# Attention taken in double steps of two tiles, one bank for two score tiles and one for two output tiles

### What does this kernel compute?

```python
for g, (window, dilation) in enumerate(((128, 1), (512, 4), (2048, 16))):
    o_g, lse_g = dilated_window_attention(q[:, :, g], k[:, :, g], v[:, :, g], window, dilation)
...
def dilated_window_attention(q, k, v, window, dilation):
    ...
    scores = jnp.einsum('bnqchd,bnkchd->bnchqk', qb, kb) * (hd ** -0.5)
    scores = jnp.where(valid[None, :, None, None], scores, -jnp.inf)
    m = jnp.max(scores, axis=-1, keepdims=True)
    e = jnp.exp(scores - m)
    den = jnp.sum(e, axis=-1)
    o = jnp.einsum('bnchqk,bnkchd->bnqchd', e, vb)
    ...
```

### What was edited?

Two steps are joined into one behind every twelfth block, from block 96. TensorE then forms the scores of two tiles, in the two halves of bank 5, and after them the outputs of two tiles, in two quarters of bank 7. Its four waits (q and k arrived, maximum taken, probabilities arrived, output copied) are made once for the pair. VectorE waits for both scores before it takes the first maximum, and still handles the tiles one after the other. ScalarE copies both outputs with one instruction of 256 columns instead of two of 128. The number of matmuls, their shapes and the transfers stay as they are, and so do the permutations on GpSimd.

```diff
--- before.py
+++ after.py
@@ -93,8 +93,8 @@
 LAG_QK, LAG_ET, LAG_PV = 4, 5, 8
 PAIRS = TILES // 2
 STEPS = TILES + LAG_PV
-FIRST_STEP, STEP_BLOCKS = 90, 6
-STEP_AT = {FIRST_STEP + STEP_BLOCKS * A: A for A in range(STEPS)}
+FIRST_STEP, PAIR_BLOCKS = 96, 12
+STEPS_AT = {FIRST_STEP + PAIR_BLOCKS * a: (2 * a, 2 * a + 1) for a in range(STEPS // 2)}
 
 
 def main_order():
@@ -103,8 +103,7 @@
     for K in range(1, KD * (SLOTS_Q + len(Z_MAIN)) + 1):
         if K % KD == 0:
             order.append(("slot", K // KD - 1))
-        if K in STEP_AT:
-            order.append(("step", STEP_AT[K]))
+        order += [("step", A) for A in STEPS_AT.get(K, ())]
     return order
 
 
@@ -920,12 +919,11 @@
                 g = A - LAG_PV
                 if 0 <= g < TILES:
                     pair, b = divmod(g, 2)
-                    act.wait_ge(pv_done, g + 1)
-                    if pair >= 2 and b == 0:
-                        act.wait_ge(o_out[pair % 2], 16 * (pair // 2))
-                    nc.scalar.activation(o_buf[:, pair % 2, b * P:(b + 1) * P], bank[7][:, 0:P],
-                                         ACT.Copy).then_inc(ot_done, 1)
                     if b:
+                        act.wait_ge(pv_done, g + 1)
+                        if pair >= 2:
+                            act.wait_ge(o_out[pair % 2], 16 * (pair // 2))
+                        nc.scalar.activation(o_buf[:, pair % 2], bank[7][:, 0:2 * P], ACT.Copy).then_inc(ot_done, 2)
                         act.wait_ge(ot_done, g + 1)
                         u, s = divmod(g - 1, NT)
                         dst = o_dram[u, :, s * P:(s + 2) * P].rearrange("p (b q) -> p b q", b=2)
@@ -1252,12 +1250,13 @@
                 if 0 <= g < TILES:
                     grp, tile = g // (HEADS * NT), g % NT
                     c0 = 0 if has_prev(grp, tile) else P
-                    dve.wait_ge(qk_done, g + 1)
+                    if g % 2 == 0:
+                        dve.wait_ge(qk_done, g + 2)
                     if g >= 1:
                         dve.wait_ge(exp_done, g)
                     if g >= 2 and g % 2 == 0:
                         dve.wait_ge(et_done, g // 2)
-                    V.tensor_tensor_reduce(out=scores_of(g), in0=bank[5][:, c0:2 * P],
+                    V.tensor_tensor_reduce(out=scores_of(g), in0=bank[5][:, g % 2 * 2 * P + c0:(g % 2 + 1) * 2 * P],
                                            in1=masks[:, c0:2 * P] if grp < 2 else masks[:, 2 * P:],
                                            scale=-SCALE,
                                            scalar=3.0e38, op0=ALU.add, op1=ALU.min,
@@ -1579,33 +1578,36 @@
 
 
             def attention(A):
-                g = A - LAG_QK
-                if 0 <= g < TILES:
-                    grp, tile = g // (HEADS * NT), g % NT
-                    prev = has_prev(grp, tile)
-                    if g == 0:
+                first = A - LAG_QK
+                if 0 <= first < TILES:
+                    if first == 0:
                         pe.wait_ge(rg_read, 2 * NJ)
-                    pe.wait_ge(qkT_in[g // 2 % 2], 16 * (g // 4 + 1))
-                    if g >= 1:
-                        pe.wait_ge(max_done, g)
-                    keys = qkT[:, prev_tile(grp, tile) if prev and grp == 0 else tile:tile + 1, 1]
-                    if prev and grp == 1:
-                        keys = qkT[:].rearrange("p (n c) w q -> p c n w q", n=2)[:, tile % 4, :, 1]
-                    T.matmul(bank[5][:, 0 if prev else P:2 * P], qkT[:, tile, 0],
-                             keys, start=True, stop=True).then_inc(qk_done, 1)
-                g = A - LAG_PV
-                if 0 <= g < TILES:
-                    grp, tile = g // (HEADS * NT), g % NT
-                    c, vb = part_of(g // NT, 2)
-                    pe.wait_ge(probsT_in[g // 2 % 2], 16 * (g // 4 + 1))
-                    if g >= 1:
-                        pe.wait_ge(ot_done, g)
-                    tiles = (prev_tile(grp, tile), tile) if has_prev(grp, tile) else (tile,)
-                    for b, t in enumerate(tiles):
-                        col = first_column(g) + b
-                        ins = T.matmul(bank[7][:, 0:P], qkv[:, c % 3, t, vb],
-                                       probsT[:, g // 2 % 2, col * P:(col + 1) * P], start=b == 0, stop=t == tile)
-                    ins.then_inc(pv_done, 1)
+                    pe.wait_ge(qkT_in[first // 2 % 2], 16 * (first // 4 + 1))
+                    if first:
+                        pe.wait_ge(max_done, first)
+                    for g in (first, first + 1):
+                        grp, tile = g // (HEADS * NT), g % NT
+                        prev = has_prev(grp, tile)
+                        keys = qkT[:, prev_tile(grp, tile) if prev and grp == 0 else tile:tile + 1, 1]
+                        if prev and grp == 1:
+                            keys = qkT[:].rearrange("p (n c) w q -> p c n w q", n=2)[:, tile % 4, :, 1]
+                        half = g % 2 * 2 * P
+                        T.matmul(bank[5][:, half + (0 if prev else P):half + 2 * P], qkT[:, tile, 0],
+                                 keys, start=True, stop=True).then_inc(qk_done, 1)
+                first = A - LAG_PV
+                if 0 <= first < TILES:
+                    pe.wait_ge(probsT_in[first // 2 % 2], 16 * (first // 4 + 1))
+                    if first:
+                        pe.wait_ge(ot_done, first)
+                    for g in (first, first + 1):
+                        grp, tile = g // (HEADS * NT), g % NT
+                        c, vb = part_of(g // NT, 2)
+                        tiles = (prev_tile(grp, tile), tile) if has_prev(grp, tile) else (tile,)
+                        for b, t in enumerate(tiles):
+                            col = first_column(g) + b
+                            ins = T.matmul(bank[7][:, g % 2 * P:(g % 2 + 1) * P], qkv[:, c % 3, t, vb],
+                                           probsT[:, g // 2 % 2, col * P:(col + 1) * P], start=b == 0, stop=t == tile)
+                        ins.then_inc(pv_done, 1)
 
             def positions(grp, tile, w):
 
@@ -1635,14 +1637,14 @@
                         used[0] = int(s == NT - 1)
                     elif s == NT - 1:
                         ins.then_inc(w_used, 1)
-                    if KD * G + k + 1 in STEP_AT:
-                        attention(STEP_AT[KD * G + k + 1])
+                    if KD * G + k + 1 in STEPS_AT:
+                        attention(STEPS_AT[KD * G + k + 1][0])
 
             def step_after(q):
 
                 def after_block(b):
-                    if KD * (SLOTS_Q + q) + b + 1 in STEP_AT:
-                        attention(STEP_AT[KD * (SLOTS_Q + q) + b + 1])
+                    if KD * (SLOTS_Q + q) + b + 1 in STEPS_AT:
+                        attention(STEPS_AT[KD * (SLOTS_Q + q) + b + 1][0])
                 return after_block
 
             for q, (kind, t, h) in enumerate(Z_MAIN):
```

### What does the profiler show before the change?

The page is one execution under the profiler, slowest core; times in us unless marked ns, Lnnn a source line. Parts: engine busy times, 40 slices in busy tenths (PEclk is TensorE's granted clock), DMA queues, the critical chain, the costliest instruction groups (busy, mean ns, idle before and its releaser), DMA issues.

```text
span 1291.5 us, 17239 instructions
## 1 busy us (share of the span) xinstructions
PE 1283.6 (99%) x5866; PEld 1064.6 (82%) x5866; DVE 772.4 (60%) x1408; ACT 456.0 (35%) x1084; POOL 541.9 (42%) x564
## 2 busy tenths in 40 slices
PE   9999999999999999999999999999999999999998
PEld 6888888888888888888888888888888888888887
DVE  6799987861676666666666651267313457247423
ACT  7455655642333243232332776211100011223100
POOL 6984434414258442673232333441185316043220
PEclk9999999999999999999999999999999999999999
DMA  7232232232376677666765676475289534149411
GB/s 249 82 99 96 75 106 66 82 128 79 72 174 157 147 184 182 144 162 148 182 163 135 181 181 188 119 266 213 82 317 399 192 124 151 64 109 204 136 41 49
DMA packets 346728, 191.43 MB, mean 148 GB/s; under 512 B 221552, under 2 KB 303504, under 8 KB 346640
## 3 DMA queue, kind: packets, MB, share of 16 engines
q1 hardware_dynamic: 305056, 112.40, 34.6%
q10 hardware_dynamic: 41584, 77.92, 16.9%
HBM read 134.79 MB, written 55.46 MB: 147 GB/s over the span
## 4 chain that ended last, share of the span: by engine, by line
PE 98%; ACT 1%; DMA 0%; DVE 0%; issue 0%; SPq 0%; ACTq 0%
PE bank L1466 31%; PE bank L1471 31%; PE bank L1470 31%; PE bank L1606 2%; PE bank L1594 2%; PE bank L1511 0%; DMA gain_mix<-in_gain_mix 0%; ACT hn L776 0%; SPq L562 0%; DVE fin L1445 0%; ACT L917 0%; ACT L893 0%; DVE x_nat L1132 0%; ACT x_junk L764 0%; PE bank L1535 0%
## 5 line engine op out<-in xcount | busy, mean ns | idle before, releaser
L702 POOL TENSOR_SCALAR ring<-raw 128x512 fp32r<-128x512 f32 x221 | 161.4, 730 | 660.8 <-PE bank L1471 423.7
L698 POOL TENSOR_TENSOR ring<-raw,ring 128x512 fp32r<-128x512 f32 x221 | 313.9, 1421 | 18.4
L1466 PE MATMUL bank<-hn,ring 128*128 128x512 f32 x640 | 251.8, 393 | 0.4 <-DVE hn L1137 0.3
L1471 PE MATMUL bank<-hn,ring 128*128 128x512 f32 x640 | 249.2, 389 | 0.0
L1470 PE MATMUL bank<-hn,ring 128*128 128x512 f32 x640 | 249.1, 389 | 0.0
L1466 PE MATMUL bank<-ring,hn 128*128 128x512 f32 x576 | 231.8, 402 | 0.0
L1471 PE MATMUL bank<-ring,hn 128*128 128x512 f32 x576 | 225.1, 391 | 0.0
L1470 PE MATMUL bank<-ring,hn 128*128 128x512 f32 x576 | 224.5, 390 | 0.0
L1466 PEld LDWEIGHTS bank<-hn,ring 128*128 128x128 f32 x640 | 120.2, 188 | 25.3 <-issue 0.8
L1471 PEld LDWEIGHTS bank<-hn,ring 128*128 128x128 f32 x640 | 120.1, 188 | 24.9
L1470 PEld LDWEIGHTS bank<-hn,ring 128*128 128x128 f32 x640 | 120.3, 188 | 24.1
(11 more groups left out here) (179 smaller groups left out, 2042.1 us busy)
## 6 DMA issues: line engine op xcount, KB each, us to landing
raw<-in_w_tail_s SPq DMA_DIRECT2D x96, 256.0 KB, 3.7
turn_dram<-qkr SPq DMA_DIRECT2D x192, 64.0 KB, 2.2
qkT<-turn_dram SPq DMA_DIRECT2D x48, 256.0 KB, 2.8
g_in<-gate_dram ACTq DMA_DIRECT2D x48, 256.0 KB, 3.6
raw<-in_w_rnn_s SPq DMA_DIRECT2D x45, 256.0 KB, 2.6
raw<-in_w_qkv_s SPq DMA_DIRECT2D x48, 192.0 KB, 3.1
gate_dram<-g_out ACTq DMA_DIRECT2D x32, 256.0 KB, 2.5
raw<-in_w_qkv_s SPq DMA_DIRECT2D x48, 128.0 KB, 2.9
```

Of the source, the lines that this page charges most:

```text
L698: nc.gpsimd.tensor_tensor(ring[:, ring_slot(p), 1], raw[:, p % RAW], ring[:, ring_slot(p), 0].bitcast(F32), ALU.subtract).then_inc(w_ready, 1)
L702: nc.gpsimd.tensor_scalar(ring[:, ring_slot(p), 0], raw[:, p % RAW], 1.0, 1.0, ALU.mult, ALU.mult).then_inc(hi_cut, 1)
L1466: ins = T.matmul(out, lhs[0], rhs[0], start=first, stop=False)
L1471: return T.matmul(out, lhs[1], rhs[0], start=False, stop=last)
```

### How fast was the old version?

| what | value |
|---|---|
| median of 3 runs | 1293.78 us (1293.5 to 1294.02) |
| profiled execution, its own time | 1293.34 us |
| its span in the trace | 1291.5 us |
| TensorE matmul busy | 1283.6 us, 99% of the span |
| VectorE, ScalarE, GpSimd busy | 60%, 35%, 42% |
| TensorE on the chain that ended last | 98% |
| of it lines 1594 (scores) and 1606 (outputs) | 2% and 2% |
| 500 to 650 us: TensorE, VectorE, ScalarE busy | 149.92, 101.86, 50.20 of 150.00 us |
| granted TensorE clock in that stretch | 1.00 |

### What did the forecast say?

The prediction took TensorE to bound the whole stretch where the change acts. It counted 1 to 2 us gained from halved changes between projection and attention, other engines adding nothing, and forecast 1292.3 us, range 1290.3 to 1294.4.

### Did it help?

Run time stayed within half a per cent, up by 0.16%.

The changed kernel takes 1296.0 us in the median of 17 runs (1294.63 to 1298.49), the kernel before in the same rounds 1293.78 us (1293.1 to 1295.65). The ratio is 1.0016 with a 95% interval of 1.0009 to 1.0022, so it is slower by some 2 us. The profiled execution took 1295.34 us with a span of 1293.5 us, 2.0 us longer than before.

A forecast was written before the change was run, and what follows sets the result against it.

The forecast's parts named there:

- only what the change takes from TensorE's own sequence counts: In the attention stretch TensorE is busy 149.92 of 150.00 us; savings on ScalarE and VectorE were said to lie off the path.
- the other engines keep their distance: Tiles pass from preparation to scores in two double steps, before at least three single; VectorE's load is 101.86 of 150.00 us.
- The way to slower that I named: VectorE's paired maxima and preparations evacuate projections late, holding TensorE about 0.1 us at each of 48 pairs: 1298 us.
- The gain on TensorE: In the attention, halving TensorE's changes between projection and attention was to gain 1 to 2 us, at most about 3.
- My price of 0.97 us for a step with 256 columns: Read at 563.77 to 565.20 us on TensorE: 1.43 us less two projection distances; applied to 44 wide tiles.
- The price of 0.45 us for a step with 128 columns: Read at 701.09 to 701.99 us on TensorE, as what a narrow step costs; applied to 52 narrow tiles.
- my sums gave 66 and 63.6 us: All attention steps on TensorE: 44 x 0.97 + 52 x 0.45 = 66 us; 469.9 us less 1782 projection distances, 63.6 us.

### Why was the prediction wrong?

I forecast 1292.3 us (1290.3 to 1294.4), a gain of 1.5 us; measured were 1296.0 us, a loss of 2.2 us.

- The main cause of the slower time is a wait that the double steps made outside TensorE. VectorE now takes two maxima and prepares two tiles behind one block, 5.5 us where it was 2.6 us. SyncE's transfers wait for its end and start 2.15 us later (3.1 us at the second place), and weight loads stand behind them in the same list. Twice in the attention, behind each of GpSimd's two permutations of the input, the last two of the eight weight pieces for the next stretch of projections are then ready 2.5 to 3.1 us later, and TensorE waits for them, 4.6 us by its starts. With these loads alone put one slot (eight blocks) earlier, ahead of the transfers, the changed kernel took 1290.55 us instead of 1296.0 us.
- The step that failed: "only what the change takes from TensorE's own sequence counts", and "the other engines keep their distance". I compared distances between preparation, scores and outputs, and these did hold: no wait for q and k or for probabilities came. I left out what else stands in SyncE's list. Before, the pieces were ready 3.1 and 1.8 us before TensorE came to them behind the first permutation, and 1.9 and 0.65 us behind the second (by the starts and lengths in the trace). The delay alone used up three of these four margins. The first, 3.1 us, went only because TensorE also came 1.1 us sooner, mostly because a single step that stood six blocks ahead of the place had moved into the double step behind it. In the other stretches of weights the same loads stand a slot earlier, and no wait appeared there.
- The way to slower that I named, two preparations in one go on VectorE, had the right origin and the wrong end. I let it hold TensorE at a bank that is evacuated late. In the trace no matmul waits for a bank; four wait for weights. With VectorE's preparation of the even tile alone put back where it was, the time fell to 1292.05 us.
- The gain on TensorE, forecast as 1 to 2 us from halved changes between projection and attention, was about right in size, by luck. With the outputs of a pair put six blocks behind its scores, so that the changes are as many as before, the kernel with the earlier loads took 1291.51 instead of 1290.55 us: about 1.0 us. But I looked for it in the steps, where there is none: a double step costs 1.75 or 0.89 us, as much as two single ones. It lies behind them. Averaged over 48 double steps, the sixteen distances after the first one sum to 3.649 us, against 3.623 us for the sixteen after these.
- My price of 0.97 us for a step with 256 columns was an outlier. That step has one output matmul, and others like it cost 0.66 us; it held a hidden wait of 0.32 us, put down to "issue", while ScalarE copied the output before it behind a table load of 1.28 us. Such waits for the output copy (1.1 us in all, with one of 0.64 us at 715 us) are gone after the change. The price of 0.45 us for a step with 128 columns was too low where it has two output matmuls (0.67 us). The two errors nearly cancel: by the starts all steps took 63.3 us, where my sums gave 66 and 63.6 us.
- So the traces give 4.6 us of new waits, less 1.4 us in the sixteen distances behind the steps and 1.2 us in the steps themselves (1.1 us of it the hidden waits): 2.0 us slower, as the spans show; the medians show 2.2 us.
- What stays open: without the new waits the changed kernel is 3.4 us below the kernel before by the medians, and 2.8 us by the spans of the two traces. The starts account for nearly all of the 2.8 us, again with about 1.4 us behind the steps and 1.2 us in them. The other 0.6 us between medians and spans were not told apart; runs of the kernel before differ by 2.5 us, and its profiled execution was one of the shorter ones. The run that gave 1.0 us for the halved changes and the starts that give 1.4 us do not agree fully either.

The Trainium skill, page "DMA: Bandwidth & Descriptors", section "Issuing engines are not separate DMA queues", says that starting transfers from several engines only saves the time of the sequencer that starts them, "which is usually small relative to the DMA itself". Here that time is not small: four weight issues take 1.92 us beside a median of 3.2 us from issue to landing, and it is the place in the issuing engine's list, behind ten issues that wait for VectorE, that cost 5.4 us (1296.0 against 1290.55 us).

### What carries over to other kernels?

When work is joined into longer steps, look not only at the engine that is full, but at every in-order list that waits for the joined step's end, and at what stands behind it in that list. For each transfer there, read how long before its use it is ready: here 0.65 to 3.1 us at four places, and a delay of 2.5 to 3.1 us broke them all, with TensorE 1.1 us sooner at the one that had most to spare. Loads that depend on nothing in the step belong ahead of its transfers.

### What was not expected of the hardware?

TensorE's price for going from float32r projections to float32 attention and back does not show in the attention matmuls. It lies in the projection matmuls behind them: the first distance is 0.318 us on average instead of 0.227 us, offset by a shorter one at the end of the step, and the next sixteen together are 0.026 us longer than later ones. A wait of 0.97 us in a row stands for a loss of 1.36 + 0.33 - 2 x 0.228 = 1.23 us by the starts, as the first distance behind it is longer as well.
